# Where VectorE's copy of the turned weights stands in a step of the attention loop

## The edit

In the steps of the attentions marked `copies_first`, VectorE's copy of job i - 2 is issued ahead of the softmax of job i (and of `post`), and no longer behind it. Six constructor calls pass it: the window attention A, the latent attention C, the grouped-query attention, both cross attentions, both neighbourhood and both differential parts. Attention B and the mLSTM ("ml", whose copies are all ScalarE's) keep the old order. The order on the other engines is unchanged, and so is what is computed.

```diff
--- before.py
+++ after.py
@@ -751,8 +751,8 @@
 
 
         class Attention:
-            def __init__(self, stage, jobs, probs, turned, per, st=None, all_act=False):
-                self.all_act = all_act
+            def __init__(self, stage, jobs, probs, turned, per, st=None, all_act=False, copies_first=False):
+                self.all_act, self.copies_first = all_act, copies_first
                 self.stage, self.jobs, self.probs, self.turned, self.per, self.st = stage, jobs, probs, turned, per, st
                 self.n, self.lag = len(jobs), len(probs) - 1
                 self.steps = range(self.n + self.lag + 1)
@@ -823,24 +823,27 @@
                     post(a, i - 1)
 
         def vector_attend(v, z, soft, done, post=None, follows=None, at={}):
+            def turned(j):
+                for c, t0, t1 in z.chunks(j):
+                    if not z.copied_by_act(j, c):
+                        v.wait_ge(*after(z.stage, "t", j, c))
+                        if j >= 2:
+                            v.wait_ge(*after(z.stage, "pv", j - 2))
+                        v.tensor_copy(z.turned[j % 2][:, t0 * P:t1 * P],
+                                      banks.of(z.stage, "t", j, c)[:, 0:(t1 - t0) * P]).then_inc(*VECTOR.up(z.stage, "tc", j, c))
             for i in z.steps:
                 if i in at:
                     at[i](v)
                 if follows and i >= z.n // 2:
                     vector_early(v, follows, i - z.n // 2)
+                if z.copies_first and z.lag <= i < z.n + z.lag:
+                    turned(i - z.lag)
                 if i < z.n:
                     soft(v, i)
                 if post and 1 <= i <= z.n:
                     post(v, i - 1)
-                if z.lag <= i < z.n + z.lag:
-                    j = i - z.lag
-                    for c, t0, t1 in z.chunks(j):
-                        if not z.copied_by_act(j, c):
-                            v.wait_ge(*after(z.stage, "t", j, c))
-                            if j >= 2:
-                                v.wait_ge(*after(z.stage, "pv", j - 2))
-                            v.tensor_copy(z.turned[j % 2][:, t0 * P:t1 * P],
-                                          banks.of(z.stage, "t", j, c)[:, 0:(t1 - t0) * P]).then_inc(*VECTOR.up(z.stage, "tc", j, c))
+                if not z.copies_first and z.lag <= i < z.n + z.lag:
+                    turned(i - z.lag)
                 if i > z.lag and (i - z.lag) % z.per == 0:
                     done(v, (i - z.lag - 1) // z.per)
 
@@ -1032,7 +1035,7 @@
                 q = qA[:, h, n * P:(n + 1) * P]
                 jobs.append(dict(scores=[((n + 1 - k0) * P, [(q, kA[:, k0 * P:(n + 1) * P])])],
                                  v=[vA[:, b, lo:lo + HD] for b in range(k0, n + 1)], place=(h * HD, HD)))
-        attA = Attention("A", jobs, probA, turnedA, A_HEADS, stA)
+        attA = Attention("A", jobs, probA, turnedA, A_HEADS, stA, copies_first=True)
 
         def scalar_queries(a, stage, t, o, low, high):
 
@@ -1285,7 +1288,7 @@
             for h in range(C_HEADS):
                 jobs.append(dict(scores=[(w, [(qC[:, h, n * P:w], kC[:, h, 0:w])])],
                                  v=[vC[:, b, h * C_V:(h + 1) * C_V] for b in range(n + 1)], place=(h * C_V, C_V)))
-        attC = Attention("C", jobs, probC, turnedC, C_HEADS, stC)
+        attC = Attention("C", jobs, probC, turnedC, C_HEADS, stC, copies_first=True)
 
         def gpsimd_c(g):
             meet(g, "B")
@@ -2106,7 +2109,7 @@
                 lo, q = HD * (h // 4), qT_gq[:, h, n * P:(n + 1) * P]
                 jobs.append(dict(scores=[(T, [(q, kT_gq.hi[:, h // 4, :]), (q, kT_gq.lo[:, h // 4, :])])],
                                  v=[va[:, b, lo:lo + HD] for b in range(NB)], place=(h * HD, HD)))
-        att_gq = Attention("gq", jobs, prob_gq, turned_gq, E_Q, st_gq)
+        att_gq = Attention("gq", jobs, prob_gq, turned_gq, E_Q, st_gq, copies_first=True)
 
         g4 = gates_of[:, :, :].rearrange("p b (r c h) -> p b r c h", r=2, c=2)
 
@@ -2500,7 +2503,7 @@
                         jobs.append(dict(scores=[(MEM, three((self.qT.hi[:, h, tok], self.qT.lo[:, h, tok]),
                                                              (self.kT.hi[:, h, :], self.kT.lo[:, h, :])))],
                                          v=[self.v[:, b, h * P:(h + 1) * P] for b in range(self.MB)], place=(h * P, P)))
-                self.att = Attention(tag, jobs, prob, turned, CA_HEADS, self.st)
+                self.att = Attention(tag, jobs, prob, turned, CA_HEADS, self.st, copies_first=True)
                 self.heads = [src[:, b, :].rearrange("p (h d) -> p h d", h=CA_HEADS)
                               for src, nb in ((self.q_tok, NB), (self.k_tok, self.MB)) for b in range(nb)]
 
@@ -2866,7 +2869,7 @@
             z.near, z.part, z.follows = nears[part], part, ("df0", "df1")[part]
             jobs = [dict(scores=z.two_passes(n, h), v=[z.v[:, b, h * HD:(h + 1) * HD] for b in range(NB)], place=(h * HD, HD))
                     for n in range(NB) for h in range(H4)]
-            z.att = Attention(z.tag, jobs, z.prob, z.turned, H4, z.st)
+            z.att = Attention(z.tag, jobs, z.prob, z.turned, H4, z.st, copies_first=True)
             NAS.append(z)
 
         def gpsimd_near(g):
@@ -2919,7 +2922,7 @@
             z.t5, z.part, z.follows = t5s[part], part, (None, "mix1")[part]
             jobs = [dict(scores=z.two_passes(n, i), v=[z.v[:, b, (i // 2) * P:(i // 2 + 1) * P] for b in range(NB)],
                          place=(i * P, P)) for n in range(NB) for i in range(4)]
-            z.att = Attention(z.tag, jobs, z.prob, z.turned, 4, z.st)
+            z.att = Attention(z.tag, jobs, z.prob, z.turned, 4, z.st, copies_first=True)
             DFS.append(z)
 
         def gpsimd_t5(g):
```

## The computation

```python
s = jnp.einsum('bhqd,bhkd->bhqk', q, k) + bias     # scores
p = jax.nn.softmax(s, axis=-1)
o = jnp.einsum('bhqk,bhkd->bhqd', p, v)
```

## Baseline

| | |
|---|---|
| time, median of 3 | 2546.38 us (2539.43 to 2548.18) |
| profiled execution | 2548.09 us, span 2546.3 us |
| busy PE / DVE / ACT / POOL | 89% / 53% / 41% / 7% |
| chain that ended last | PE 54%, DVE 8%, ACT 3%, issue 3% |
| first differential part, 1910 to 1951 us | PE 33.67, DVE 32.38, ACT 22.87 us busy of 41.00 |
| last differential part, 1960 to 2008 us | PE 35.08, DVE 34.90, ACT 25.19 us busy of 48.00 |
| grouped-query part, 938 to 1006 us | PE 63.84, DVE 39.78, ACT 36.80 us busy of 68.00 |

### Profiler output for the unedited kernel

The page is one execution under the profiler, slowest core; times in us unless marked ns, Lnnn a source line. Parts: engine busy times, 40 slices in busy tenths (PEclk is TensorE's granted clock), DMA queues, the critical chain, the costliest instruction groups (busy, mean ns, idle before and its releaser), DMA issues.

```text
span 2546.3 us, 29041 instructions
## 1 busy us (share of the span) xinstructions
PE 2256.4 (89%) x11240; PEld 1820.6 (72%) x11240; DVE 1361.6 (53%) x2323; ACT 1050.7 (41%) x1658; POOL 176.0 (7%) x171
## 2 busy tenths in 40 slices
PE   7899788399884799979899999998997798999999
PEld 5788667355442688878678887877886687788877
DVE  1425363588775474475555553356557555555533
ACT  2324252277664344354443332244335444433322
POOL 2100100201102010210000001022000000000100
PEclk8799899599997899989999999999988999999999
DMA  7327411799997211102223332241110131233222
GB/s 234 117 93 169 108 67 38 295 337 376 380 382 258 65 38 34 67 17 100 67 66 99 99 96 86 99 141 40 57 50 1 67 100 54 79 99 100 99 87 79
DMA packets 137919, 308.23 MB, mean 121 GB/s; under 512 B 16643, under 2 KB 84227, under 8 KB 124815
## 3 DMA queue, kind: packets, MB, share of 16 engines
q1 hardware_dynamic: 118384, 242.32, 27.2%
q0 software_dynamic: 19392, 63.98, 8.3%
HBM read 275.25 MB, written 38.33 MB: 123 GB/s over the span
## 4 chain that ended last, share of the span: by engine, by line
PE 54%; DVE 8%; ACT 3%; issue 3%; DMA 0%; POOL 0%; DVEq 0%; POOLq 0%; ACTq 0%
PE bank L349 15%; PE bank L351 15%; PE bank L350 15%; PE bank L345 5%; PE bank L789 1%; PE bank L558 1%; ACT w_hi L512 1%; DVE prob_df L857 1%; DVE w_lo L422 0%; DVE prob_na L857 0%; ACT w_hi L417 0%; ACT prob_na L868 0%; DVE w_lo L519 0%; DMA y<-rows_out,dest 0%; DVE st_ca L874 0%
## 5 line engine op out<-in xcount | busy, mean ns | idle before, releaser
L422 DVE TENSOR_TENSOR w_lo<-raw,w_hi 128x2048 fp32r<-128x2048 f32 (+1 forms) x107 | 248.0, 2317 | 396.2 <-ACT w_hi L417 396.2
L417 ACT CAST w_hi<-raw 128x2048 fp32r<-128x2048 f32 (+1 forms) x107 | 202.7, 1894 | 413.5 <-PE bank L351 413.5
L349 PE MATMUL bank<-hT_hi,w_hi 128*128 128x512 f32 x888 | 349.1, 393 | 0.1
L350 PE MATMUL bank<-hT_lo,w_hi 128*128 128x512 f32 x888 | 348.0, 392 | 0.0
L351 PE MATMUL bank<-hT_hi,w_lo 128*128 128x512 f32 x888 | 348.0, 392 | 0.0
L349 PE MATMUL bank<-w_hi,hT_hi 128*128 128x512 f32 (+4 forms) x832 | 304.2, 366 | 11.3 <-DVE hT_lo L576 4.5
L350 PE MATMUL bank<-w_lo,hT_hi 128*128 128x512 f32 (+4 forms) x832 | 302.1, 363 | 0.0
L351 PE MATMUL bank<-w_hi,hT_lo 128*128 128x512 f32 (+4 forms) x832 | 301.7, 363 | 0.0
L349 PEld LDWEIGHTS bank<-hT_hi,w_hi 128*128 128x128 f32 x888 | 168.4, 190 | 36.7 <-issue 2.0
L350 PEld LDWEIGHTS bank<-hT_lo,w_hi 128*128 128x128 f32 x888 | 168.4, 190 | 35.2
L351 PEld LDWEIGHTS bank<-hT_hi,w_lo 128*128 128x128 f32 x888 | 168.1, 189 | 35.4
(11 more groups left out here) (602 smaller groups left out, 3810.3 us busy)
## 6 DMA issues: line engine op xcount, KB each, us to landing
gate_up<-in_w_experts SPq DMA_DIRECT2D x64, 1024.0 KB, 26.3
raw<-in_ffn_w_up SPq DMA_DIRECT2D x88, 512.0 KB, 4.5
down<-in_w_experts SPq DMA_DIRECT2D x32, 1024.0 KB, 27.7
raw<-in_ffn_w_down SPq DMA_DIRECT2D x22, 1024.0 KB, 4.8
rows_in<-qB POOLq DMA_DIRECT2D x1, 12032.0 KB, 65.0
raw<-in_ev_w_in SPq DMA_DIRECT2D x10, 1024.0 KB, 5.0
xg<-rows_in POOLq DMA_DIRECT2D x32, 256.0 KB, 8.7
rows_out<-yo POOLq DMA_DIRECT2D x32, 256.0 KB, 6.5
```

The lines of the kernel that those rows point to most:

```text
L349: pe.matmul(dst, w[0], m[0], start=start, stop=False)
L350: pe.matmul(dst, w[0], m[1], start=False, stop=False)
L417: a.copy(h.hi[:, 0:n], raws[i % N_RAW][:, 0:n]).then_inc(*SCALAR.up("w hi", i))
L422: v.tensor_tensor(h.lo[:, 0:n], raws[i % N_RAW][:, 0:n], h.hi[:, 0:n].bitcast(F32), ALU.subtract).then_inc(*VECTOR.up("w lo", i))
```

## Forecast, written ahead of the run

The prediction took no single engine as the bound, but a ScalarE and VectorE loop in second halves of attentions with a following stage. It summed 13 us lost and 5 won to 8 slower, and predicted 2553 us, range 2540 to 2562.

## Timing with the edit

New time over old: 1.0075, so slower.

| | before | with the change |
|---|---|---|
| median | 2541.20 us of 7 (2532.28 to 2548.18) | 2558.57 us of 7 (2556.00 to 2562.76) |
| profiled execution | 2548.09 us, span 2546.3 us | 2556.00 us, span 2554.2 us |

The kernel is slower: the ratio is 1.0075, with a 95% interval of 1.0057 to 1.0092, some 19 us. The two profiled executions lie only 7.9 us apart, because that of before is one of its longest, 6.9 us over the median of seven, and that with the change is its shortest, 2.6 us under its median. So the traces are used for where the time goes and the runs for how much. VectorE and ScalarE were busy for as long as before (1361.6 and 1361.1 us, 1050.7 and 1047.2 us), and the instruction counts are equal. TensorE's busy time rose from 2256.4 to 2264.8 us for the same 11240 products. No work was added.

The account below looks back on a forecast made before the run.

Parts of the forecast that it names:

- a loop of exponential, cast, subtraction and maximum: Second halves of attentions with a following stage: the moved copy lengthens the ScalarE and VectorE loop by 0.6 us per two jobs.
- this loses 13.2 us in all: Loop halves: 7.2 us neighbourhood and last differential, 1.5 grouped-query, 2 latent, 2.5 both cross and first window attentions.
- 5 us are won where TensorE waited for the copy: Places where VectorE copies late, behind a head output and a softmax: 3 us, and the other first halves 2 more.
- 8 us are lost: Whole kernel: 13 us lost and 5 won, so 8 slower; chance 0.46 of slower by over 0.3%.
- the 2 us that the other first halves were to win: First halves of other attentions: 2 us won from TensorE's waits for VectorE's late copy.
- 3 us are won in the first differential part: Places like the first differential part's 1.30 us wait: copy starts 0.8 us earlier; three or four give 3 us.
- The other side that was named: If TensorE's copy wait sets most jobs' pace, 0.7 us returns at about 25 copies: 2530 us; faster by over 0.3%, chance 0.17.

## Afterwards

### Why the prediction came out right

**What was said: in the steps with a following weight a loop of exponential, cast, subtraction and maximum sets the pace, and a copy put between subtraction and maximum costs 0.6 us in every second job.** This step was right. It is the main cause of the slowdown, and the runs show it. The kernel went from 2541.20 to 2558.57 us, 0.75% slower. In the neighbourhood parts and the last differential part every second exponential of the loop came 3.48 instead of 2.88 us after the one before, in the grouped-query part 3.24 instead of 2.65, in the latent attention 2.97 to 3.10 instead of 2.64, in the window attention 2.98 instead of 2.65 and in the cross attentions 2.50 instead of 2.17. Over the eight parts that have such a loop, four jobs in each, this is 15.3 us between exponentials. With the copy ahead of the softmax in those steps alone the exponentials lost the same 15.3 us and the kernel was 0.44% slower (0.27 to 0.62), some 11 us, at the granted clock of the kernel before, 0.942. Some came back behind the last exponential: in both neighbourhood parts the last product stood 4.9 us behind it, before 6.1 and 6.5. With the whole change, but the copy one instruction further ahead, before the subtraction, it took 0.9994 of the old time, and the loop had its old 2.88 us in the neighbourhood parts: there VectorE was idle for ScalarE's cast anyway.

**What was said: this loses 13.2 us in all, and 5 us are won where TensorE waited for the copy, so 8 us are lost.** The direction and the range held (2540 to 2562, measured 2558.57). The sum was too small: about 19 us by the ratio. That the range held is in part luck. It was laid around a median of 2546.38 of three runs, and seven runs gave 2541.20; as a difference it reached from 6 us faster to 16 slower, and the medians lie 17.4 us apart. (The 2553 itself is 6.6 us above that base, not the 8 of the sum.) The 13.2 us of the loops were near the 15.3 measured between exponentials: 7.2 were said and 7.2 found for the neighbourhood and last differential parts, 1.5 and 2.4 for the grouped-query part, 2 and 1.7 for the latent attention, 2.5 and 4.0 for the cross and window attentions. The term that was wrong is the 5 us of gain, above all the 2 us that the other first halves were to win. No gain is to be seen there. With the copy first in the plain steps alone the kernel was 0.25% slower (0.08 to 0.43), some 6 us.

**Where those 6 us may come from.** VectorE takes its instructions in order. In a plain step it now waits for the transposes of the old job, copies them, and only then takes the maximum of the new one. In the step shown below TensorE had ended the scores of that job 1.08 us before the maximum began. In the middle of a plain stretch this is harmless: TensorE works without a wait at 1.79 us a job, and the exponentials, now 1.19 and some 2.4 us apart by turns, keep some 3.6 us for two jobs as before. But the last plain step hands its delay to the loop's exponentials, which have no slack: in the neighbourhood parts the eighth exponential came 11.27 instead of 10.33 us after the first. The two orders of the same stretch, VectorE's rows of the kernel before and with the change:

```profile
1756.76 0.69 DVE L857 CUSTOM_DVE_ANT_0 prob_na<-bank,near 128x512 f32<-128x512 f32 x1
...
1757.58 0.69 DVE L842 COPY turned_na<-bank 128x512 f32<-128x512 f32 x1
```

```profile
1756.62 0.69 DVE L832 COPY turned_na<-bank 128x512 f32<-128x512 f32 x1 [0.32 <-PE bank L789]
1757.23 0.68 DVE L860 CUSTOM_DVE_ANT_0 prob_na<-bank,near 128x512 f32<-128x512 f32 x1
```

The wait of 0.32 us and the copy's 0.6 us now stand ahead of the maximum and add up to about that 0.94 us. With the old order put back in this one step and in the loop, the 10.33 us came back and the kernel stood at 1.0006 (0.9990 to 1.0021) of the old time. That this offset is the cause of the 6 us is argued, not shown. The intervals of the two kernels overlap. The kernel with the copy ahead of the subtraction has the same 11.27 us and lost nothing: its neighbourhood parts took 37.45 and 37.59 us in the trace, before 39.48 and 39.83, as the last product came 3.1 and 3.3 us behind the last exponential instead of 6.1 and 6.5. And the clock is a rival. The runs with the copy first in the plain steps alone had a granted clock of 0.940, those of the kernel before 0.942, which by the estimate below is worth 4 to 5 us.

**What was said: 3 us are won in the first differential part, where the copy stood behind an output and a softmax.** There is no loop of this kind in that part. Its wait of 1.30 us fell to 0.71, and the part became 1.13 us shorter in the two traces. But with the old order there it took 38.55, 36.20 and 37.68 us in three kernels, with the new one 37.42, 35.94, 37.42 and 36.59 in four: 0.6 us between the means, in a spread of over 2. No gain near 3 us is there, and a small one is not shown.

**The other side that was named, 2530 us if TensorE's waits for the copy set the pace.** They did get shorter: before instructions on the tile of the differential parts from 36.1 to 21.2 us in all. The pace did not follow. ScalarE's wait for the maximum grew, in the differential parts from 35.0 to 40.3 us and in the neighbourhood parts from 30.7 to 40.0. The Trainium skill (Perfetto Trace Analysis, Optimization Strategy) says to look for the gaps on the engine that one optimizes for and to make what ends them start sooner. Here the trace disagrees as far as that goes by itself: TensorE's gaps did end with VectorE's copy, the copy was moved ahead, those gaps shrank, and the kernel lost 19 us, mainly because the instruction that was moved back, the maximum, stood in a loop between two other engines.

**What stays open.** By the two traces the attention parts lose 10.4 us, by the runs the kernel loses some 19. The granted clock of TensorE (1 stands for 2.4 GHz) can account for the difference. In the 46 runs of the kernel before that stood beside the experiments the time follows it: the six at 0.945 took 2533.9 us on average, the fourteen at 0.940 took 2545.2, some 2 us for each 0.001. The seven runs with the change had 0.935 to 0.941, on average 0.938, the 46 of before 0.942. That is an estimate of 8 us by the clock and of 11 us at equal clock, and the two traces, at 0.940 and 0.941, lie 7.9 us apart. With the copy ahead of the subtraction the clock was 0.946, by the same estimate worth 8 us, for a time 2 to 4 us less than before: at equal clock that kernel would be some 4 to 6 us slower than before, and not even with it. The clock moved with the kernel's order, and it is not shown by what. Nor is it shown that a lower clock is the cause of longer time and not its companion. Part A's gain of 1.32 us in the traces can't be put down to the change: the first half of A was as short in a kernel that kept the old order there (6.78 us from the first to the eighth exponential, for 9.15 before and 7.05 with the change).

### What to carry to other kernels

Before an instruction is moved ahead on an in-order engine, find the loop that sets the pace of that stretch: take one instruction of it, here the exponential, measure its period, and follow what releases it round to itself. An instruction between two links of that loop costs the time from its start to the next one's start at each turn, here 0.60 us, whoever else gains from it; the same instruction leaves the loop's period as it is where the engine is idle within the loop, and costs its 0.60 us again in the turns in which that engine has no idle time. Where a stretch with slack hands over to a loop, look at the last step too: here it delayed the loop's exponentials by 0.94 us, though whether the kernel paid for it stays open. And before a difference of under 1% is put down to an order, compare the granted clocks of the runs.

### What the runs showed of the hardware

With the slower loop TensorE's clock was lower in one neighbourhood part, and not in the other. These are the rows of the first neighbourhood part, in the kernel before, with the change, and with the copy ahead of the subtraction; the columns are the stretch, its length, busy time and instructions of TensorE (PE), its weight loads (PEld), VectorE, ScalarE and GpSimd, the granted clock, the DMA share and GB/s:

```profile
1745.70:1786.80 41.10, 34.05 (x224) 30.39 (x224) 25.29 (x71) 22.24 (x50) 0.00 (x0) 0.90 0.16 52
```

```profile
1745.20:1788.50 43.30, 38.27 (x225) 33.02 (x224) 25.18 (x71) 21.82 (x50) 0.00 (x0) 0.82 0.15 50
```

```profile
1739.60:1778.70 39.10, 33.87 (x225) 28.98 (x224) 25.22 (x71) 21.81 (x50) 0.00 (x0) 0.91 0.15 48
```

The same matmuls kept TensorE busy 38.27 us with the change and 33.87 us with the copy further ahead, at a granted clock of 0.82 and 0.91: more of the stretch ran at 1.2 GHz instead of 2.4. The second neighbourhood part, before and with the change, doesn't repeat it; its clock was lower before:

```profile
1828.80:1868.90 40.10, 35.36 (x219) 32.52 (x219) 24.02 (x67) 21.21 (x48) 0.00 (x0) 0.81 0.17 53
```

```profile
1830.20:1872.10 41.90, 36.17 (x219) 31.20 (x219) 23.86 (x67) 20.67 (x48) 0.00 (x0) 0.83 0.15 51
```

In these two parts of the kernel before and of the one with the change, the first half of the jobs ran at 1.00, with a single wait of TensorE, 1.0 us, at its start. The low clock lies in the loop half, where TensorE waits again and again. The Trainium skill (TensorE: Matmul & The Clock Gate, Part 1: The HAM clock gate) says that the array's clock depends on how busy TensorE has recently been and that the point at which it changes varies from run to run. The traces agree with both: the low clock lies where TensorE waits for the slower loop, and runs of the kernel before alone had a granted clock from 0.938 to 0.949 over the whole span. Over the two profiled executions it was 0.940 before and 0.941 with the change, but these two are a long one and the shortest of theirs. Over all runs it was 0.942 before and 0.938 with the change on average, so it may hold some 8 of the 19 us (an estimate from the times of the kernel before at 0.940 and at 0.945). Where in the kernel it lies is not settled by one trace of each.
